# Attention scores of a decoder layer on one core: blocks 1 to 3 in 64x64 quarters over the allowed keys, with the bank waits at the transpose ahead

### What does this kernel compute?

```python
def dilated_window_attention(q, k, v, window, dilation):
    ...
    # 128-query blocks against the previous + current key block of the residue class
    s = jnp.einsum('brhnqe,brhnke->brhnqk', qb, kw) * (HEAD_DIM ** -0.5)
    dist = BLK + qi - ki
    mask = (dist >= 0) & (dist <= span) & (blk * BLK + ki - BLK >= 0)
    s = jnp.where(mask, s, -jnp.inf)
    m = jnp.max(s, axis=-1, keepdims=True)
    p = jnp.exp(s - m)
    denom = jnp.sum(p, axis=-1, keepdims=True)
    o = jnp.einsum('brhnqk,brhnke->brhnqe', p, vw) / denom
    ...

def reference(x, ...):
    h = rms_norm(x, g_mix[l])
    z = h @ w_in[l]
    q, k, v, u, gate_a, gate_s = jnp.split(z, SPLIT_POINTS, axis=-1)
    a = dilated_attention(q, k, v, g_q[l], g_k[l])
    y = gelu(s5_ssm(u, ...))
    s_out = (y @ w_glu_a[l]) * jax.nn.sigmoid(y @ w_glu_b[l])
    mix = jax.nn.sigmoid(gate_a) * (a @ w_attn_proj[l]) + jax.nn.sigmoid(gate_s) * s_out
    x = x + mix @ w_out[l]
    h2 = rms_norm(x, g_ffn[l])
    return x + (jax.nn.silu(h2 @ w_ffn_gate[l]) * (h2 @ w_ffn_up[l])) @ w_ffn_down[l]
```

### Which lines change?

In blocks 1 to 3 of a pair (n > 0) the stationary tile of a scores matmul now holds 64 queries and not 128, so that each matmul uses one quarter of the array: head h picks the 64 rows, half c of the queries the 64 columns. For group 0, half c multiplies with 192 keys that begin at 64 c; for group 1 with all 128 keys; for group 2 with the 64 keys at 64 c. The columns left out are those where the mask holds -1e30 for every query of the half. Block 0 is as before, in another order of the loops. The two waits for VectorE's reading of banks 4 and 5, which stood ahead of the first matmul of each head, are now one wait ahead of the last transpose that precedes the scores.

```diff
             def scores(i, n):
 
+
+
                 heads = (slice(0, 64), slice(64, 128))
-                k0 = 0 if n else P
-                q = slice(n * P, (n + 1) * P)
-                for h in range(2):
-                    if n:
-                        pe.wait_ge(misc_dve, MD_S + md_scores(2 * n - 2 + h) + MD_PAIR * i)
-                    T.matmul(ps[:, 4 + h, k0:256], qT[heads[h], 0, q], kT[heads[h], 0, n * P - P + k0:n * P + P],
-                             start=True, stop=True)
-                for g in (1, 2):
-                    for h in range(2):
-                        ins = T.matmul(ps[:, 4 + h, (g + 1) * P:(g + 2) * P], qT[heads[h], g, q], kT[heads[h], g, q],
-                                       start=True, stop=True)
-                        if g == 2:
-                            ins.then_inc(scores_done, 1)
+                for g in range(3):
+                    for c in range(2 if n else 1):
+                        first, count = ((64 * c, 192) if n else (P, P), (256, P), (384 + 64 * c, 64) if n else (384, P))[g]
+                        key = n * P + first - (P, 256, 384)[g]
+                        m = slice(64 * c, 64 * c + 64) if n else slice(0, P)
+                        for h in range(2):
+                            ins = T.matmul(ps[m, 4 + h, first:first + count], qT[heads[h], g, n * P + m.start:n * P + m.stop],
+                                           kT[heads[h], g, key:key + count], start=True, stop=True)
+                            if g == 2 and c == (1 if n else 0):
+                                ins.then_inc(scores_done, 1)
 
             def turn_prob(i, u):
                 pe.wait_ge(prob_done, 8 * i + u + 1)
                 if u:
                     pe.wait_ge(misc_act, MA_Y + ma_probT(u - 1) + MA_PAIR * i)
                 for x in range(0 if u // 2 else 1, 3):
+                    if x == 2 and u in (0, 2, 4):
+                        pe.wait_ge(misc_dve, MD_S + md_scores(u + 1) + MD_PAIR * i)
                     ins = T.transpose(ps[:, 6, x * P:(x + 1) * P], prob[u % 4][:, x * P:(x + 1) * P], ident[:, :])
                 ins.then_inc(prob_turned, 1)
```

### Where does the old version spend its time?

How to read it: one execution, slowest core, us unless ns; L and a number is a source line. 1 busy time by engine, 2 the same in 40 slices (tenths; PEclk the granted TensorE clock), 3 DMA queues, 4 the chain that set the end, 5 groups by cost and what they waited for, 6 DMA issues and landing times.

```text
span 855.3 us, 15076 instructions
## 1 busy us (share of the span) xinstructions
PE 848.7 (99%) x5171; PEld 729.5 (85%) x5171; DVE 571.8 (67%) x790; ACT 361.2 (42%) x575; POOL 250.2 (29%) x266
## 2 busy tenths in 40 slices
PE   9999999999999999999999999999999999999998
PEld 8888788888887888888877888889999999888886
DVE  6458976567934564545587666889999999533334
ACT  6312353313345665756333343444545544222221
POOL 0689995010020000001220220056666664000000
PEclk9999999999999999999999999999999999999999
DMA  8439237634465543512635232332334333322212
GB/s 312 148 107 238 75 123 147 216 121 137 132 220 161 172 139 107 169 50 78 179 118 197 78 105 89 100 88 85 113 109 115 105 98 114 103 93 92 92 70 98
DMA packets 103494, 108.87 MB, mean 127 GB/s; under 512 B 11712, under 2 KB 69296, under 8 KB 103328
## 3 DMA queue, kind: packets, MB, share of 16 engines
q1 hardware_dynamic: 96544, 94.25, 35.4%
q10 hardware_dynamic: 5504, 10.52, 3.8%
q0 software_dynamic: 1408, 3.61, 1.9%
HBM read 94.38 MB, written 13.96 MB: 127 GB/s over the span
## 4 chain that ended last, share of the span: by engine, by line
PE 93%; DVE 4%; issue 1%; POOL 1%; ACT 0%; DMA 0%; SPq 0%; ACTq 0%; POOLq 0%
PE ps L1555 46%; PE ps L1870 18%; PE ps L1890 13%; PE ps L1832 6%; PE ps L1750 2%; PE ps L1779 1%; PE ps L1721 1%; PE ps L1735 1%; DVE early L1075 1%; PE ps L1725 1%; PE ps L1591 1%; PE ps L1602 1%; DVE late L1537 1%; DVE w_lo L1427 1%; DVE h_lo L1423 1%
## 5 line engine op out<-in xcount | busy, mean ns | idle before, releaser
L660 DVE TENSOR_TENSOR w_lo<-w_raw,w_hi 128x1024 fp32r<-128x1024 f32 x109 | 139.3, 1278 | 204.7 <-ACT w_hi L654 204.7
L654 ACT ACTIVATE w_hi<-w_raw 128x1024 fp32r<-128x1024 f32 x109 | 115.3, 1058 | 282.1 <-PE ps L1555 160.3
L1555 PE MATMUL ps<-w_hi,hT_hi 128*128 128x512 f32 x280 | 109.6, 392 | 0.7 <-DVE early L993 0.7
L1555 PE MATMUL ps<-w_hi,hT_lo 128*128 128x512 f32 x280 | 109.0, 389 | 0.0
L1555 PE MATMUL ps<-w_lo,hT_hi 128*128 128x512 f32 x280 | 109.0, 389 | 0.0
L1555 PE MATMUL ps<-hT_hi,w_hi 128*128 128x512 f32 x224 | 91.8, 410 | 0.0
L1555 PE MATMUL ps<-hT_hi,w_lo 128*128 128x512 f32 x224 | 87.7, 392 | 0.0
L1555 PE MATMUL ps<-hT_lo,w_hi 128*128 128x512 f32 x224 | 87.4, 390 | 0.0
L498 POOL TENSOR_TENSOR early<-early 128x16 f32<-128x16 f32 (+5 forms) x125 | 76.0, 608 | 9.7
L1870 PE MATMUL ps<-h_hi,w_hi 128*128 128x256 f32 x256 | 72.8, 285 | 0.6 <-DVE w_lo L1427 0.5
L1870 PE MATMUL ps<-h_lo,w_hi 128*128 128x256 f32 x256 | 72.4, 283 | 0.0
(11 more groups left out here) (249 smaller groups left out, 1793.0 us busy)
## 6 DMA issues: line engine op xcount, KB each, us to landing
w_raw<-in_w_in SPq DMA_DIRECT2D x108, 256.0 KB, 3.7
w_raw<-in_w_ffn_down SPq DMA_DIRECT2D x44, 256.0 KB, 2.8
w_raw<-in_w_ffn_gate SPq DMA_DIRECT2D x64, 128.0 KB, 2.2
w_raw<-in_w_ffn_up SPq DMA_DIRECT2D x64, 128.0 KB, 2.4
z_d<-early ACTq DMA_DIRECT2D x7, 1024.0 KB, 5.0
late<-z_d SPq DMA_DIRECT2D x96, 64.0 KB
w_raw<-in_w_out SPq DMA_DIRECT2D x16, 256.0 KB, 3.0
late<-z_d SPq DMA_DIRECT2D x12, 256.0 KB
```

Source lines behind the costliest of these rows:

```text
L654: nc.scalar.activation(w_hi[:, j % WSPL], w_raw[:, j % WRAW], ACT.Copy).then_inc(w_hi_done, 1)
L660: nc.vector.tensor_tensor(w_lo[:, j % WSPL], w_raw[:, j % WRAW], w_hi[:, j % WSPL].bitcast(F32), ALU.subtract).then_inc(w_lo_done, 1)
L1555: ins = T.matmul(ps[:, bank0 + m], lhsT, rhs, start=first and h == 0 and k == 0, stop=last and h == 1 and k == 2)
```

### How long did it take before?

| | |
|---|---|
| device time, median of 3 (lowest to highest) | 857.26 us (856.96 to 857.64) |
| the profiled execution's own time | 857.08 us |
| its span, instructions | 855.3 us, 15076 |
| PE / PE weight loads busy | 99% / 85% |
| VectorE / ScalarE / GpSimd busy | 67% / 42% / 29% |
| granted TensorE clock in 40 slices of the span | 9 tenths or more in all |
| attention stage, from the first scores to the last probability transpose | 257.5 to 388.2 us |

### Did it help?

New time over old: 1.0084, so slower.

| | before | changed |
|---|---|---|
| device time, median (lowest to highest), us | 857.33 (856.96 to 857.64) | 864.50 (864.06 to 865.67) |
| span of the profiled execution, us | 855.3 | 863.1 |
| one scores block (blocks 1 to 3), first start to the next matmul, us | 1.08 | 0.82 |
| one pair, from one pair's first transposes to the next's, us | 35.93 | 37.37 |

The ratio is 1.0084 with a 95% interval of 1.007 to 1.0099: 7.2 us slower, where 3.0 us faster was forecast.

The account below looks back on a forecast made before the run. TensorE, busy 99% of the span, was taken to bound the kernel. Shorter scores (2.5 us) and the waits' handling (0.5 us) summed to about 3.0 us less: 854.3 us, range 852.6 to 856.0.

Parts of the forecast that it names:

- What bounds the stage: Kernel and this stage: TensorE, busy 99% of the span, bounds; cuts come off the end unless another engine is waited for.
- What a scores block saves: Scores of one later block: 3072 columns in quarters take 0.87 us instead of 1.08, saving 0.21 us.
- That 12 such savings reach the end: Scores of 12 blocks: 0.21 us saved in each takes 2.5 us off the kernel's time.
- That the moved wait holds nothing: Bank waits moved to the transposes: VectorE has read the banks 1.5 us before, so nothing should be held.
- The 0.5 us for the waits' own handling: Idle time ahead of the 12 scores groups, 2.0 us: 0.5 us of it goes, between 0 and 1.5.
- The strongest way to slower: Scores quarters sharing rows run two at a time: 0.45 us more a block, kernel 862.7 us; chance of any slowdown 0.05.

### Why was the prediction wrong?

The main cause: the change moved TensorE's wait for VectorE's read of block 2's second scores bank from behind the value products to ahead of them, and that read is late. TensorE stood for 1.9 us once in each of the four pairs (7.5 us in all by the list of waits), 2.09 us a pair counted by starts. Four pairs lost 8.4 us by that and 1.5 us more by a lower granted clock after the first stop, and won 2.6 us by shorter scores (0.65 us a pair): 7.3 us, beside 7.2 us measured. The old scores with only the waits moved took 866.25 us against 857.25, ratio 1.0098; the quarters with the waits back ahead of the scores took 856.87 us, ratio 0.9992.

- **What bounds the stage.** Said: TensorE, at 99% of the span, so its time comes off the end as long as no other engine becomes the one that is waited for. The condition is what failed. In the kernel before, TensorE stood almost nowhere, but VectorE's low part of a weight tile was ready at 300.21 us for a matmul that started at 300.26, and its read of block 2's second bank ended at 309.99 while the scores had begun at 309.91. A busy TensorE doesn't mean that the others are early.
- **What a scores block saves.** Said: 0.21 us, from 1.08 to 0.87, on column counts at 0.85 ns and a fixed 0.22 us. Measured 0.82 us, a saving of 0.26. This step held, a little better than said. By the Trainium skill, page "TensorEngine Tiling (Array Packing)", section "Tiling Modes", a 64x64 configuration gives four independent tiles; the trace agrees, with 24 instructions over 3072 columns in 0.82 us where two at a time would need an estimated 1.31 us for the columns alone (0.85 ns a column, from the transposes of the trace before).
- **That 12 such savings reach the end.** Said: 2.5 us. With the waits back where they were only block 2's did: a pair took 35.70 us against 35.93, and the kernel 856.87 against 857.25, within the measurement's uncertainty. Block 1's went into the wait for the low weight part (four times, 1.2 us in all). Block 3's went into the read of the second bank, which held head 1, and into a ScalarE copy that the next transposes need (0.40 us of waiting where it was 0.23) and that stands behind ScalarE's work on that same bank. When VectorE read that bank ahead of the weight split, block 3's arrived too: 35.31 us a pair, 854.89 us.
- **That the moved wait holds nothing.** Said: no cost. This is the step that failed and turned the sign: it cost 2.09 us a pair. It was read from one block: VectorE had read the banks of block 1 at 301.6 us, 1.5 us ahead of the transposes, and that was taken for all 12. Of the three waits of a pair two have such room (in the kernel before, block 0's banks were read by 295.74 us, 1.45 us ahead of the transposes at 297.19), and the third has none: block 2's second bank was read by 309.99 us, 2.2 us behind the start of the transposes at 307.81. In block 2 VectorE puts a weight split between the reads of head 0 and head 1, and the value products, 1.68 us that had covered the delay, stood between the old and the new place of the wait. With that one wait of the three put back ahead of its scores the kernel took 856.66 us.
- **The 0.5 us for the waits' own handling.** Nothing came of it: 0.17 us of idle time stands ahead of each scores group with the waits before the scores or before the transpose (2.0 to 2.2 us, 12 times). By the Trainium skill, page "TensorEngine Tiling (Array Packing)", section "Tiling Modes", changing the tiling mode drains TensorE. The trace agrees as far as it goes: the gap of 0.17 us stands where tiles of 128 rows, transposes ahead of blocks 1 and 2 and value products ahead of block 3, are followed by 64-row tiles, wherever the wait is. No kernel here leaves out the change of form alone.
- **The strongest way to slower.** Named was that the quarters run only two at a time, 862.7 us. The time, 864.5 us, came out near it by chance, for another reason: the quarters did run four at a time.
- **The clock** wasn't in the forecast. After the stop in the first pair TensorE's granted clock was 0.50, the 1.2 GHz level, from 274.6 to 278.0 us, and the value products took 3.19 us instead of 1.68, 1.5 us more.

### What carries over to other kernels?

Before a wait is moved ahead of other work, read for each of its instances when its releaser ends and what stood between the old and the new place: one instance with 1.5 us of slack says nothing of a neighbour, and here one of three turned 3 us of forecast gain into 7.2 us of loss. On an engine that is busy 99% of the span, the list of waits is nearly empty for producers that are just in time; compare the end of each producer with the start of its user before a cut in the busy engine is counted, since the cut ends where the first of them becomes the bound. Where a read that releases a bank stands behind a longer piece of work of the same engine that is needed later, try swapping the two: here, with the waits moved and the quarters in place, it turned 864.5 us into 854.9, where the quarters without the swap and with the old waits gave 856.9.

### What did the runs show of the hardware?

A stop of TensorE of 1.87 us in the first pair was followed by a granted clock of 0.50 (the 1.2 GHz level), from 274.6 to 278.0 us in the changed kernel. In the kernel with the old scores and the moved waits the same stop, 1.86 us, ended at 274.64 us and the clock was at 0.50 from 275.7 to 279.1 us. In both kernels the stops in the other three pairs were just as long, and the clock stayed at 1.00. What tells these stops apart was not tried. The mean clock of the span was 0.996 to 0.998 in all 8 executions of these two kernels and 0.999 or 1.000 in all 30 of the three kernels without the stop; one of 25 executions of the kernel before also had 0.997 and took 860.63 us, so a fall is not tied to these stops alone.

Four 64x64 quarters ran at once with moving tiles of 192, 128 and 64 columns, two halves of one bank being written side by side, and took 0.82 us, 0.17 us over the 0.65 us that their columns need by an estimate from 0.85 ns a column; three at a time would need 0.87 us for the columns alone. The halves before took 0.21 us over their columns' 0.87 us.
